# Old rows and old keys in channel-major form, squares added over channels, key cache copied in device memory

### What does this kernel compute?

```python
xn = rms_norm(hp, norm_pre_mix[l])                 # x * g / sqrt(mean(x*x) + eps), D_MODEL = 2048
q, k, v, gb, gc, hc = split_proj(xn @ w_in[l])
a = swa_prompt(q, k, v, attn_sinks[l], bias_band, mask_band)    # window of 128 old tokens
...
# swa_sample: the sample's 128 old keys are used and handed back with the new one
kk = jnp.concatenate([kbuf.astype(k.dtype), k.reshape(DB, T, N_KV_HEADS, HEAD_DIM)], axis=1)
s = jnp.einsum('btkgd,bskd->bkgts', qs, kk) + rel_bias_lookup(table, d)
...
return o, kk[:, -WB:], vv[:, -WB:]
```

### Which lines change?

The host hands over the 128 old rows with channels on partitions (`x_prev`), and the samples' old keys likewise (`cache_kt`), beside the old form of the keys. The old rows land in a tile `x_p`; VectorE multiplies them by the gain into `xt`, all at once; ScalarE then squares `x_p` in place, VectorE adds the squares over the 16 channel blocks, and one matmul against a column of ones adds over partitions. The old keys land directly in `kd`. The key cache's copy goes from device memory to device memory without a tile between. The transposes of both and the copies behind them are gone, as are four of the seven small copies of scales.

```diff
@@ SyncE
-                sp.dma_start(x_q[:, 0:3], x_in[:, 0:3]).then_inc(x_in_own, 16)
+                sp.dma_start(x_q[:], x_in).then_inc(x_in_own, 16)
                 for c in LEADS:
                     if c == ASK_PREV:
-                        sp.dma_start(x_q[:, 3:GROUPS], x_in[:, 3:GROUPS]).then_inc(x_in_prev, 16)
+                        sp.dma_start(x_p[:], x_prev).then_inc(x_in_prev, 16)
@@ GpSimd
                 pool.wait_ge(chunk_used, ASK_KC)
-                pool.dma_start(kc[:], cache_k).then_inc(kcache_in, 16)
+                pool.dma_start(kd[:, :, :, 0:WINDOW], cache_kt).then_inc(kcache_in, 16)
...
-                pool.wait_ge(kcache_in, 16)
-                pool.dma_start(k_cache, kc[:]).then_inc(stored, 16)
+                pool.dma_start(k_cache, cache_k).then_inc(stored, 16)
@@ ScalarE
-                act.wait_ge(x_in_prev, 16)
-                for i, g in enumerate(PREVS):
-                    square(N_PREV, i, x_q[:, g])
+                act.wait_ge(xp_ready, 1)
+                nc.scalar.activation(x_p[:], x_p[:], ACT.Square).then_inc(squared, 1)
                 root_of(N_PREV, X_SUM)
...
-                act.wait_ge(kv_scale_ready, GROUPS)
+                act.wait_ge(kv_scale_ready, len(OWNS))
...
-                nc.scalar.activation(zkv[:, 1], ps[:, 3], ACT.Identity, scale=kv_scale[:, 1:2]).then_inc(zkv_ready, 1)
+                nc.scalar.activation(zkv[:, 1], ps[:, 3], ACT.Identity, scale=scale_of(N_PREV, 0)).then_inc(zkv_ready, 1)
@@ TensorE
                     if g in PREVS:
-                        pe.wait_ge(xp_ready, g - C)
+                        pe.wait_ge(xp_ready, 1)
...
                     if c == E_PREV:
-                        pe.wait_ge(x_in_prev, 16)
-                        for g, bank in zip(PREVS, XP_BANK):
-                            if bank in X_BANK:
-                                pe.wait_ge(x_ready, X_BANK.index(bank) + 1)
-                            for i in range(SUBS):
-                                mm = turned(ps[:, bank, P * i:P * i + P], x_q[:, g, P * i:P * i + P])
-                            mm.then_inc(xp_t, 1)
-                        sum_squares(N_PREV, X_SUM)
+                        pe.wait_ge(filled, 5)
+                        pe.wait_ge(xp_summed, 1)
+                        lo, hi = COLS[N_PREV]
+                        nc.tensor.matmul(ps[:, X_SUM, lo:hi], xp_sum[:], fold[:, 0:1], start=True, stop=True).then_inc(sums_done, 1)
                     if c == E_REL:
...
-                        pe.wait_ge(xp_ready, 4)
+                        pe.wait_ge(x_ready, 3)
...
-                    if c == E_KC:
-                        pe.wait_ge(kcache_in, 16)
-                        for t in range(KVT):
-                            for i in range(NS):
-                                at = (t * NS + i) * P
-                                mm = turned(ps[:, KC_BANK, at:at + P], kc[:, i, t * P:t * P + P])
-                        mm.then_inc(kcache_t, 1)
...
                     if c == E_SD:
...
+                        pe.wait_ge(kcache_in, 16)
@@ VectorE
                 inverse(N_OWN)
-                for i, g in enumerate(PREVS):
-                    dve.wait_ge(xp_t, i + 1)
-                    scaled_gains(XP_BANK[i], g).then_inc(xp_ready, 1)
+                dve.wait_ge(x_in_prev, 16)
+                nc.vector.tensor_tensor(xt[:, :, len(OWNS) * GN:], x_p[:], over(vec[:, V_PRE_MIX:V_PRE_MIX + KT], PREV),
+                                        ALU.mult).then_inc(xp_ready, 1)
+                dve.wait_ge(squared, COLS[N_PREV][1])
+                nc.vector.tensor_reduce(xp_sum[:], x_p[:].rearrange("p k t -> p t k"), AX.X, ALU.add).then_inc(xp_summed, 1)
                 inverse(N_PREV)
...
-                dve.wait_ge(kcache_t, 1)
-                nc.vector.tensor_copy(kd[:, :, :, 0:WINDOW].rearrange("p t s n -> p (t s) n"),
-                                      ps[:, KC_BANK, 0:KVT * NS * P].rearrange("p (a n) -> p a n", n=P)).then_inc(kcache_out, 1)
@@ host
+        old_keys = np.asarray(cache_k)[0, mine].reshape(NS, WINDOW, KVT, P)
+            x_prev=np.ascontiguousarray(tokens[at - WINDOW:at].reshape(PREV, KT, P).transpose(2, 1, 0)), ...
+            cache_kt=np.ascontiguousarray(old_keys.transpose(3, 2, 0, 1)),
```

More of the change, by code:

```diff
@@ L93, with build_program @@
 UN = UW - HALO
-def build_program(nc, x_in, weights, narrow, cache_k, cache_v, state, rel_bias, sinks, sinks_dec,
+def build_program(nc, x_in, x_prev, weights, narrow, cache_k, cache_kt, cache_v, state, rel_bias, sinks, sinks_dec,
                   key_mask, constants, gains, onehot, y_q, kv_rows, u_rows, k_cache, v_cache, bias_rows):
@@ L123, in build_program @@
         over_prevs = e + len(OWNS) * ROW * 4
-        x_q, e = place("x_q", [P, GROUPS, ROW], e)
+        x_q, e = place("x_q", [P, len(OWNS), ROW], e)
+        x_p, e = place("x_p", [P, KT, PREV], e)
         part_a0, _ = place("part_a0", [P, SLOT], over_prevs)
         mix, e = place("mix", [P, KT, 3 * GN], e)
-        kc, e = place("kc", [P, NS, KV], e)
+        xp_sum, e = place("xp_sum", [P, PREV], e)
         vc, e = place("vc", [P, NS, KV], e)
@@ L152, in build_program @@
         e = max(e, conv_end)
-        kv_scale, e = place("kv_scale", [P, 2], e)
+        kv_scale, e = place("kv_scale", [P, 1], e)
         zc, e = place("zc", [P, 3, WIDTH[S_C]], e)
@@ L203, in build_program @@
         squared, sums_done, root_ready, rstd_ready = sem("squared"), sem("sums_done"), sem("root_ready"), sem("rstd_ready")
-        x_t, x_ready, xp_t, xp_ready = sem("x_t"), sem("x_ready"), sem("xp_t"), sem("xp_ready")
+        x_t, x_ready, xp_summed, xp_ready = sem("x_t"), sem("x_ready"), sem("xp_summed"), sem("xp_ready")
         kv_scale_ready, v_new_in = sem("kv_scale_ready"), sem("v_new_in")
@@ L211, in build_program @@
         biasd_done, biasd_out = sem("biasd_done"), sem("biasd_out")
-        kcache_t, kcache_out, k_new = sem("kcache_t"), sem("kcache_out"), sem("k_new")
+        k_new = sem("k_new")
         q_out, kv_out = sem("q_out"), sem("kv_out")
@@ L305, in working @@
             return engine.If(engine.partition_id() % STEP == WORKING) if STEP > 1 else nullcontext()
-        REL_BANK, BD_BANK, KC_BANK = 4, (5, 6), 7
+        REL_BANK, BD_BANK = 4, (5, 6)
         S_BANK, SD_BANK = 4, 4
         PP_BANK, PO_BANK, PV_BANK, PD_BANK, PDO_BANK, PVD_BANK = 4, 6, 4, 6, 7, 6
-        X_BANK, XP_BANK = (4, 5, 6), (7, 4, 5, 6)
+        X_BANK = (4, 5, 6)
         HP_BANK, H_BANK = (7, 1, 2), (0, 7, 0)
@@ L314, in build_program @@
         ASK_PREV, ASK_KC = 5, 2
-        E_PREV, E_REL, E_KC = 6, 7, 8
+        E_PREV, E_REL = 6, 7
         E_QT, E_KVT, E_S, E_SD, E_P, E_PV, E_PD, E_PVD, E_UT, E_BT = 9, 13, 15, 18, 21, 25, 27, 29, 31, 37
@@ L319, in build_program @@
         N_OWN, N_PREV, N_MIX, N_HP, N_Y = range(5)
-        COLS = [(0, 3), (3, GROUPS), (GROUPS, GROUPS + 3), (GROUPS + 3, GROUPS + 6), (GROUPS + 6, GROUPS + 9)]
+        COLS = [(0, 3), (3, 4), (4, 7), (7, 10), (10, 13)]
         ROOTS = [1, 2, 3, 6, 7]
@@ L732, in _ @@
                     if c == E_KVT:
-                        pe.wait_ge(kcache_out, 1)
                         pe.wait_ge(zkv_ready, 2)
@@ L904, in _ @@
                 inverse(N_OWN)
-                for i, g in enumerate(PREVS):
-                    dve.wait_ge(xp_t, i + 1)
-                    scaled_gains(XP_BANK[i], g).then_inc(xp_ready, 1)
+                dve.wait_ge(x_in_prev, 16)
[3 more added lines that the diff above has]
+                nc.vector.tensor_reduce(xp_sum[:], x_p[:].rearrange("p k t -> p t k"), AX.X, ALU.add).then_inc(xp_summed, 1)
                 inverse(N_PREV)
[L909 to L912, removed]
+                for g in OWNS:
+                    rows = slice(GN * g, GN * g + GN)
+                    nc.vector.tensor_copy(kv_scale[rows, 0:1], rstd[rows, g:g + 1]).then_inc(kv_scale_ready, 1)
                 dve.wait_ge(sink_in, 32)
@@ L1110 @@
         rows = np.concatenate([tokens[at:at + OWN], np.asarray(x_sample)[mine, 0], tokens[at - HALO:at],
-                               np.zeros((GN - NS - HALO, D), np.float32), tokens[at - WINDOW:at]])
+                               np.zeros((GN - NS - HALO, D), np.float32)])
+        old_keys = np.asarray(cache_k)[0, mine].reshape(NS, WINDOW, KVT, P)
         key_mask = np.where(np.arange(KEYS) + OWN * a < before, MASKED, 0.0).astype(np.float32)
         shares.append(dict(
-            x_in=np.ascontiguousarray(quads(rows)), weights=weights, narrow=narrow,
+            x_in=np.ascontiguousarray(quads(rows)),
+            x_prev=np.ascontiguousarray(tokens[at - WINDOW:at].reshape(PREV, KT, P).transpose(2, 1, 0)), weights=weights, narrow=narrow,
             cache_k=np.ascontiguousarray(np.asarray(cache_k)[0, mine].reshape(NS, WINDOW, KV).transpose(1, 0, 2)),
+            cache_kt=np.ascontiguousarray(old_keys.transpose(3, 2, 0, 1)),
```

### What does the profiler show before the change?

How to read it: one execution, slowest core, us unless ns; L and a number is a source line. 1 busy time by engine, 2 the same in 40 slices (tenths; PEclk the granted TensorE clock), 3 DMA queues, 4 the chain that set the end, 5 groups by cost and what they waited for, 6 DMA issues and landing times.

```text
span 509.1 us, 11493 instructions; the slowest of 8 cores (446.8 to 509.1 us)
## 1 busy us (share of the span) xinstructions
PE 487.4 (96%) x5351; PEld 187.3 (37%) x5351; DVE 323.4 (64%) x234; ACT 49.7 (10%) x129; POOL 15.2 (3%) x29
## 2 busy tenths in 40 slices
PE   3969999999999999999999999999999999999995
PEld 3534346575643233233233332334343333322222
DVE  1003003411389147948969948969879799999943
ACT  3012000500020023010001010001000010000002
POOL 3000122000100000000000000000000000000000
PEclk9989999999999999999999999999999999999998
DMA  7999999989999997999999999999999999999951
GB/s 276 424 426 425 333 337 426 428 351 339 337 366 413 430 395 279 427 431 426 426 427 429 425 429 423 426 425 423 421 426 429 427 426 426 427 426 429 426 245 62
DMA packets 16367, 199.48 MB, mean 392 GB/s; under 512 B 2043, under 2 KB 2253, under 8 KB 3392
## 3 DMA queue, kind: packets, MB, share of 16 engines
q1 hardware_dynamic: 15120, 195.57, 93.2%
q0 software_dynamic: 1056, 2.96, 1.6%
q10 hardware_dynamic: 144, 0.22, 0.1%
HBM read 197.24 MB, written 1.50 MB: 390 GB/s over the span
## 4 chain that ended last, share of the span: by engine, by line
PE 75%; DMA 10%; DVE 7%; issue 6%; SPq 1%; ACT 0%
PE ps L633 62%; DMA ring<-in_weights 10%; DVE part_b L890 7%; PE ps L628 5%; PE ps L593 3%; PE ps L547 2%; SPq L351 1%; PE ps L784 0%; PE ps L768 0%; PE ps L773 0%; PE ps L604 0%; PE ps L747 0%; DVE y_sb L1029 0%; SPq L305 0%; DVE zg L875 0%
## 5 line engine op out<-in xcount | busy, mean ns | idle before, releaser
L633 PE MATMUL ps<-ring,xf 128*32 128x512 f32 (+1 forms) x1976 | 197.3, 557 | 0.0
L633 PEld LDWEIGHTS ps<-ring,xf 128*32 128x32 f32 x1976 | 63.4, 110 | 127.4 <-issue 127.4
L633 PE MATMUL ps<-ring,h_op 128*32 128x512 f32 x896 | 98.9, 593 | 3.2 <-DMA ring<-in_weights 3.2
L633 PE MATMUL ps<-ring,xt 128*32 128x256 f32 x1536 | 88.7, 388 | 5.0 <-DMA ring<-in_weights 5.0
L890 DVE SCALAR_TENSOR_TENSOR part_b<-ring,h_op,part_b 128x2048 f32<-128x2048 f32 x38 | 86.2, 2347 | 0.1
L890 DVE SCALAR_TENSOR_TENSOR part_a<-ring,xf,part_a 128x2048 f32<-128x2048 f32 (+1 forms) x36 | 75.3, 2167 | 0.0
L890 DVE SCALAR_TENSOR_TENSOR part_b<-ring,xf,part_b 128x2048 f32<-128x2048 f32 (+1 forms) x34 | 70.9, 2156 | 0.0
L633 PEld LDWEIGHTS ps<-ring,xt 128*32 128x32 f32 x1536 | 49.5, 112 | 40.6 <-DMA ring<-in_weights 6.0
L633 PEld LDWEIGHTS ps<-ring,h_op 128*32 128x32 f32 x896 | 27.9, 110 | 71.7 <-issue 60.1
L633 PE MATMUL ps<-ring,mix 128*32 128x512 f32 x336 | 37.0, 593 | 0.0
L628 PE MATMUL ps<-ring,xt 128*32 128x512 f32 x224 | 28.1, 595 | 0.0
(11 more groups left out here) (141 smaller groups left out, 180.0 us busy)
## 6 DMA issues: line engine op xcount, KB each, us to landing
ring<-in_weights SPq DMA_DIRECT2D x76, 2048.0 KB, 15.2
ring<-in_narrow SPq DMA_DIRECT2D x16, 1536.0 KB, 12.2
ring<-in_weights SPq DMA_DIRECT2D x8, 1024.0 KB, 15.1
x_q<-in_x_in SPq DMA_DIRECT2D x1, 1024.0 KB, 19.1
x_q<-in_x_in SPq DMA_DIRECT2D x1, 768.0 KB, 5.2
bias<-bias_rows POOLq DMA_DIRECT2D x2, 384.0 KB, 12.1
gain<-in_gains POOLq DMA_DIRECT2D x1, 768.0 KB, 22.0
out_y_q<-y_sb SPq DMA_DIRECT2D x3, 256.0 KB, 2.0
```

The lines of the kernel that those rows point to most:

```text
L633: mm = nc.tensor.matmul(acc(s_, g)[GN * j:GN * j + GN], operand(s_, g, k), slot_of(c)[:, at:at + n], start=opens, stop=k == last and not ( ...
```

### How fast was the old version?

| what | value |
|---|---|
| median of 3 runs | 510.93 us (510.76 to 510.96) |
| the profiled execution's own time | 510.84 us |
| its span, slowest core (core 3) | 509.1 us |
| spans of the working cores 1, 3, 5, 7 | 507.0, 509.1, 508.8, 507.5 us |
| TensorE busy | 487.4 us, 96% of the span |
| VectorE busy | 323.4 us, 64% |
| ScalarE, GpSimd busy | 49.7 us, 15.2 us |
| read from HBM, written | 197.24 MB, 1.50 MB |
| chain that ended last | PE 75%, DMA 10%, DVE 7%, issue 6% |

### What was predicted before the run?

The weight stream bounds until about 32.5 us, TensorE to about 200, then full DMA engines. The sum was 510.9 - 2.5 (transposes) + 0.5 (short key rows) = 508.9 us, between 507.4 and 510.9 eight times in ten.

### Faster or slower?

The kernel needs nearly the same time, 0.48% less.

| | before | after |
|---|---|---|
| median of 5 runs each, same chip | 510.76 us (510.35 to 510.96) | 508.19 us (506.93 to 508.29) |
| ratio, 95% interval | | 0.9952 (0.9939 to 0.9966) |
| the profiled execution, its span | 510.84 us, 509.1 us | 508.19 us, 506.4 us |
| spans of cores 1, 3, 5, 7 | 507.0, 509.1, 508.8, 507.5 us | 504.9, 504.7, 506.4, 504.8 us |

The changed kernel is faster by 0.48%, or 2.57 us by the medians, and the interval lies clear of 1. The forecast was 508.9 us, between 507.4 and 510.9. All medians and ranges in this document leave out two executions in which the working cores of one die ran at a lower clock: 544.56 us of the kernel before, and 521.15 us of the kernel with the short load twice.

A forecast was written before the change was run, and what follows sets the result against it.

The forecast's parts named there:

- TensorE sets the pace from 32 to 200 us: Between 32.5 and about 200 us, TensorE's savings start the full DMA stretch earlier by as much and should reach the end.
- The saving is 2.5 us: On TensorE: sixteen transposes of old rows, 1.90 us, and four of old keys, 0.59 us, go; squares' matmul stays small.
- The chain multiply, square, reduce: After the old rows land at 24.76 us: about 2.5 us each, 7.5 together, ready near 32.3, wanted at 37.0.
- The shorter key rows cost the early stream 0.5 us: In the DMA-bound start: old keys landing in 512-byte rows in place of 1 KB add about 0.5 us.
- The copy of the key cache in device memory: In the middle of the kernel: it moves the same bytes where DMA has room; no cost was counted.
- The way to slower: Early stream: short rows cost 2 us or more, weights and squares come late, ending at 512.4 us; slower by over 0.2%: 0.08.

The follow-up runs named there:

- the short load twice: The changed kernel with the load of the old keys in rows of 512 bytes issued twice, the second into an unused tile: 509.27 us, ratio to before 0.9977.
- the long load twice: The changed kernel with the keys' part undone and its old-key load (2 KB per partition) issued twice: 509.40 us, ratio to before 0.9969.

### Why was the prediction right, and the term that was too large?

The main cause of the measured 2.57 us is TensorE's own time early in the kernel: twenty transposes of 2.49 us that stood in its instruction stream at 37 and 50 us are gone. With that work put back alone, everything else of the change kept, the kernel took 510.72 us against 508.19, and the kernel before, run beside it, 510.56.

- *TensorE sets the pace from 32 to 200 us, so what it saves there moves all that follows.* This held. On one and the same core (5) the hole in the DMA engines' work near 196 us came about 2 us earlier, the engines then moved 426 GB/s from 200 to 440 us as before, and the last long wait for weights began 2.20 us earlier (459.59 against 461.79 us). The same transposes put at 425 us cost only 0.17 us by the medians (508.36 us; 0.4 us against the kernel before beside it), since TensorE waits 3.2 us for weights behind that place. Where between 200 and 425 us a saving stops counting was not tried.
- *The saving is 2.5 us.* The rows gave 1.90 + 0.59 = 2.49 us. The matmul of the squares, which the forecast held equal, grew from 0.12 to 0.31 us, since it now stands right behind the chunk's matmuls (with the transposes back ahead of it, it took 0.12 us again); the projection of keys and values, no longer interrupted, shrank by 0.14 us. Together 2.4 us on one core.
- *The chain multiply, square, reduce is ready at about 32.3 us and wanted at 37.0.* The conclusion held, its sizes did not. The square took 1.91 us and the multiply 2.29 where 2.5 each were taken, and the reduction took 3.6 to 3.7 us. That the chain ends at 32.6 to 33.0 us, near the forecast, is luck: two terms were too large and one too small. And TensorE comes at 35.1 us already on the cores that run chunk 6 at the full clock. So the room was about 2.3 us on the tightest core and not 4.7.
- *The shorter key rows cost the early stream 0.5 us.* This term was too large: the runs give 0.1 to 0.2 us. It makes up some half of the 0.7 us by which the forecast of 508.9 lay above the result; another 0.2 is that the kernel before took 510.76 us beside it, not 510.93. With the measured terms the sum is 510.76 - 2.4 + 0.1 to 0.2, about 508.5 us; the last 0.3 us lie within the interval. The term was scaled from the stretch in which the bias rows are loaded, which are other loads. The first loads' end, read from the start of chunk 6, moved by about 0.1 us, which is no more than the scatter between kernels with the same loads: mean 32.40 us over four cores with the short rows, 32.31 with the keys' part alone undone (the old keys land in the old form, and TensorE transposes them). From 17 to 25 us the full DMA engines moved 401 to 408 GB/s with the short rows and 416 to 420 without them, an estimated 0.2 us. The kernel with the keys' part undone took 508.80 us, so the keys' part gives 0.6 to 0.8 us, about the price of its four transposes, and the rows' part about 1.8 us. The Trainium skill, page "DMA: Bandwidth & Descriptors", section "Specifications", gives 512 bytes as the least transfer that keeps line rate; the new rows are of just that length, and by this rule the term should have been zero. The trace agrees nearly, to the 3% of the rate just given. The forecast also took the old form of the keys for rows of 1 KB; it was one piece of 2 KB for each partition. With the load issued twice, the first loads ended 1.07 us later in short rows and 0.61 us later in the long form, the bytes alone; the rates give about 0.2 us for each short load there too. The second short load was also issued later than the second long one, so the row length is the likely cause and not the only possible one.
- *The copy of the key cache in device memory falls where DMA has room.* It was issued at 76.3 us, landed 9.3 us later where it took 10.6 before, and no engine waited for it. It was not undone alone; TensorE's work put back alone restores the time before within 0.2 us, so no more than that is left for it.
- *The way to slower*, in which the weights come late and the squares after TensorE wants them, did not happen: chunk 6 started at 32.3 to 32.5 us, before 32.2 to 32.5.

### What carries over to other kernels?

Before pricing a saving on an engine that reads as busy everywhere, find the last place where the other bound (here the DMA engines) still runs short of work. In this kernel a saving ahead of it reached the end in full. One behind it may only lengthen a wait: the same 2.5 us cost 2.5 near 40 us and 0.2 to 0.4 at 425 us. A layout made by the host that saves transposes on such an engine is worth their durations, as long as the engines that take over are idle then; read when the result is wanted on the fastest core too, not only on the slowest.

### What did the runs show of the hardware that was not expected?

**Which core is slowest is set by where a few microseconds at half clock fall.** TensorE waits 2.5 to 3.6 us for weights ahead of chunk 5, near 27 us, and its granted clock then falls once to the lower of its two levels (1.2 in place of 2.4 GHz). On some cores this falls on chunk 5. On the others chunk 5 runs at the higher level, TensorE waits 2 us or more again, and chunk 6 pays. Core 1 of the kernel before:

```profile
27.60 4.48 PE L633 MATMUL ps<-ring,xt 128*32 128x256 f32 x48 [2.68 <-DMA ring<-in_weights]
32.49 2.80 PE L633 MATMUL ps<-ring,xt 128*32 128x256 f32 x48 [0.40 <-DMA ring<-in_weights]
```

and core 3 of the same execution:

```profile
27.62 2.80 PE L633 MATMUL ps<-ring,xt 128*32 128x256 f32 x48 [2.89 <-DMA ring<-in_weights]
32.53 4.48 PE L633 MATMUL ps<-ring,xt 128*32 128x256 f32 x48 [2.11 <-DMA ring<-in_weights]
```

with a granted clock for core 3 from 34 to 35 us of 0.50 (the figure before the DMA share of 0.93 and the 393 GB/s):

```profile
34.00:35.00 1.00, 1.00 (x13) 0.44 (x8) 0.00 (x0) 0.00 (x0) 0.00 (x0) 0.50 0.93 393
```

At chunk 5 the 1.68 us vanish in the next wait for weights; at chunk 6 they reach the end: spans of 509.1 and 508.8 us on cores 3 and 5 against 507.0 and 507.5 on 1 and 7. In the profiled executions of all seven kernels, the working cores with a chunk 6 of 4.47 or 4.48 us are those with the longest spans. After the change only core 5 had it (506.4 us against 504.7 to 504.9), and in the one run of 506.93 us no working core's span was above 505.0 us, which fits a run in which none had it, though no trace of it shows its chunk 6. The two fastest of the 29 executions of the kernel before, 508.83 and 508.94 us, likewise have no span over 507.1 us. So most of the width of the intervals seems to come from this. The Trainium skill, page "TensorE: Matmul & The Clock Gate", section "What's actually happening", says that the point of transition varies from run to run with the phase of the chip's own count in which the first matmul falls; the two patterns here, on cores whose chunks start within 0.1 us of each other, are in keeping with it, though no run here shows what picks the pattern.

**The reduction over the blocks took 1.6 times the multiply.** Adding 16 blocks of 128 columns took VectorE 3.64 to 3.73 us on the four cores, and the multiply over the same 128x2048 numbers 2.29 us. The Trainium skill, page "VectorE: DVE Perf Modes", section "Rules for kernel authors", calls `tensor_reduce` the slowest operation of that engine. For these two operations the trace agrees. What the reading across blocks adds is not shown, as no reduction of neighbouring numbers of this size was measured.

**A second load of many rows waited for the first.** With the short load issued twice GpSimd stood for 7.0 to 7.4 us before it issued the second, and began it 0.3 to 0.4 us after the first had landed, on all four cores; with the long load twice it issued it 0.5 us behind the first. A short load has 512 rows of 512 bytes, a long one 128 of 2 KB. The same wait stands in the kernels before and after between the two loads of the bias rows, 512 rows of 768 bytes each: 11.5 to 11.8 us before, 11.7 to 12.6 us after. Such a load can thus hold up the engine that issues the next one. Whether the number of rows or their length does it was not separated.
